# Loading four cache pages side by side: 32 partitions each, four consecutive rows per partition

## The chip, the cores and the metric

The kernel runs on one core of one Trainium2 chip, in float32. The metric is the device time of one execution in microseconds, lower is better; the figure given for a kernel is the median of its runs.

## What is computed

One layer of a hybrid decoder for two groups of tokens that share all weights: a prompt of 1024 tokens and 8 sample tokens, each with 2048 cached positions. A sample token's attention is the part that matters here. Its cache is paged: 16 pages of 128 rows, found through a page table, in two pools (a row of 256 values in `cache_ckv`, a row of 64 in `cache_krope`).

```python
past_ckv = cache_ckv[l, page_table].reshape(dec_b, past, KV_RANK)
past_kr = cache_krope[l, page_table].reshape(dec_b, past, QK_ROPE)
keys_ckv = jnp.concatenate([past_ckv, ckv], axis=1)
keys_kr = jnp.concatenate([past_kr, kr], axis=1)
o_lat = latent_attention(q_lat, q_rope, keys_ckv, keys_kr, mask_s)
...
# latent_attention: s = (q_lat . ckv + q_rope . kr) * SM_SCALE; p = softmax(s); o = p . ckv
...
# peer_block, for each token and each of 8 heads: the 16 best of 16384 experts
u = expert_u[experts]
v = expert_v[experts]
a = jax.nn.gelu(jnp.einsum('td,thkd->thk', x, u).astype(jnp.float32), approximate=False)
return jnp.einsum('thk,thkd->td', (g * a).astype(x.dtype), v)
```

All 2048 cached rows of a sample token are visible to it, so the softmax and the sum over keys don't depend on the order in which the keys are taken, as long as the scores and the values are in the same order.

## The kernel before

The prompt is cut into 8 tiles of 128 tokens; the sample tokens are a ninth, short tile. The kernel is a software pipeline over tiles. While the expert stage of tile `it` runs, the front stages (norm, projections, attention, output projection, expert selection) of tile `it + 1` run beside it. The expert stage has 32 groups of 4 slots. For each slot POOL gathers 128 rows of `expert_u` and of `expert_v` (4 KB a row, 512 KB a gather, line 1404) into rings of 8 slots, `u_ring` and `v_ring`; DVE takes the dot products with the u rows (`dot_group`, line 1275), ACT and DVE make weights of them, and PE adds the weighted v rows into `acc` (`v_group`, line 676). POOL refills a slot of `u_ring` when DVE has used it (`u_free`) and a slot of `v_ring` when PE has (`v_free`). The function `beside` spreads the front stages over the 32 groups.

In the last of these rounds the front stages are those of the sample tile. Among them are 36 stages called `pages`, two beside each group: the 16 pages of each of 8 sample tokens `b`, in quarters `q` of 4 pages (`QUARTERS` = 4, `QP` = 4). Stage `(b, q)` on PE does, in this order (`pages_stage`, lines 641 to 666): the scores of the quarter before (`page_scores`, lines 596 and 597), the transposes of this quarter's pages (`page_turn`, lines 617 and 618), small transposes of scores (line 609), and at `q` = 2 the weighted sum of the 16 pages of token `b - 1` (`page_values`, lines 634 to 637). ACT (line 887) and DVE (lines 1095 and 1096) copy the turned pages out of PSUM, and the next stage's scores wait for the copies.

A page lies row by row on the 128 partitions. Page `n` of token `b` is 256 columns of `ckv_rows` or `ckvT` (even `b`) or of `work` (odd `b`), and 64 columns of `w_ukT` or of the end of `work`. So there are two sets of buffers, one for even and one for odd tokens. SP loads the pages, two DMAs each:

```python
def load_page(b, n, what):
    page = sp.value_load(page_table_sb[0:1, b * NPAGES + n:b * NPAGES + n + 1], min_val=0,
                         max_val=a["cache_ckv"].shape[1] - 1)
    for dst, src in what:
        sp.dma_start(dst, a[src][0, bass.ds(page, 1)].rearrange("a k r -> k (a r)"))\
            .then_inc(pages_loaded[b % 2][n // QP], 16)
```

The `ckv` pages of token 0 are loaded early, its `krope` pages once the buffer of `w_ukT` is free. For every `b` of 2 and more SP first waits for `page_pv` = `b - 1` (line 375), which PE's `page_values(b - 2)` raises, then issues 16 times a `ckv` and a `krope` DMA. `page_turn` waits for a quarter's 8 DMAs at line 614. After the pages SP goes on with the weight pieces of the output and query projections.

Of the kernel before, what the change touches and what calls it, by code (L numbers as in the profile page):

```python
# [26 lines left out]
P = 128  # L27
# [3 lines left out]
TILES = SEQ // P  # L31
# [8 lines left out]
KV = 256  # L40
# [31 lines left out]
QP = NPAGES // QUARTERS  # L72
# [57 lines left out]
def build(nc, a, out):  # L130

    with ExitStack() as ctx:
        def sb(name, shape, dt=F32):
            return ctx.enter_context(nc.sbuf_tensor(name, shape, dt))
# [44 lines left out]
        work = sb("work", [P, 5 * D])  # L179
# [35 lines left out]
        prompt_keys = [ckv_rows[:, :, :], ckvT[:, :, :].rearrange("p c (n r) -> p (c n) r", r=KV)]  # L215
        pages_kr = [w_ukT[:, :, :].rearrange("p h (n r) -> p (h n) r", r=ROPE),
                    work[:, NPAGES * KV:NPAGES * (KV + ROPE)].rearrange("p (n r) -> p n r", r=ROPE)]

        def page_rows(b, n):
            if b % 2:  # L220
                return work[:, n * KV:(n + 1) * KV]
            return prompt_keys[n // TILES][:, n % TILES, :]

        pages_T = rows_next[:, :, :].rearrange("p a b -> p (a b)")[:, 0:3 * 512].rearrange("p (c k) -> p c k", c=3)

        XN2_PLACE = 3
# [57 lines left out]
        def _(sp):  # L284
# [12 lines left out]
            r = 0  # L297
            for name in ("g_mix_norm", "g_q", "g_kv", "g_attn_out", "g_conv_out"):
                n = a[name].shape[1] // P
# [48 lines left out]
            def load_page(b, n, what):  # L348
                page = sp.value_load(page_table_sb[0:1, b * NPAGES + n:b * NPAGES + n + 1], min_val=0,
                                     max_val=a["cache_ckv"].shape[1] - 1)  # L350
                for dst, src in what:
                    sp.dma_start(dst, a[src][0, bass.ds(page, 1)].rearrange("a k r -> k (a r)"))\
                        .then_inc(pages_loaded[b % 2][n // QP], 16)

            load_x(TILES, SB)
# [4 lines left out]
            sp.wait_ge(on.olat_kept, TILES * H)  # L360
            sp.wait_ge(on.pages_table_loaded, 16)
            for n in range(NPAGES):
                load_page(0, n, [(page_rows(0, n), "cache_ckv")])
            for k in range(3, N_IN + WR):
                load_w(TILES, k)

# [1 line left out]
                sp.wait_ge(event, TILES + 1)  # L368
            sp.wait_ge(on.conv_stored, 3 * 16)
            for n in range(NPAGES):  # L370
                load_page(0, n, [(pages_kr[0][:, n, :], "cache_krope")])
            for b in range(1, SB):

                if b >= 2:
                    sp.wait_ge(on.page_pv, b - 1)
                for n in range(NPAGES):
                    load_page(b, n, [(page_rows(b, n), "cache_ckv"), (pages_kr[b % 2][:, n, :], "cache_krope")])
            for k in range(N_IN + WR, PIECES):
                load_w(TILES, k)

# [1114 lines left out]
```

## Time and profile before

| | |
|---|---|
| median of 3 runs | 3814.37 us (3812.0 to 3823.43) |
| the profiled execution | 3814.72 us, span 3812.9 us from first to last instruction |
| mean granted TensorE clock | 0.849 of full speed |
| PE, DVE, ACT, POOL busy | 72%, 61%, 22%, 62% of the span |
| DMA packets | 371476, 1321.03 MB, mean 346 GB/s |
| POOL's gathers, share of 16 DMA engines | 74.6% |
| SP's and others' loads (q1), share | 15.5% |

A share is an average over stages that have different limits: through most of the kernel the 16 DMA engines are busy nearly all the time, and in the stretch with the page stages (from about 3299 to 3590 us) PE is. What an edit to the page loads is worth has to be read from that stretch. q0 is the queue of POOL's gathers, q1 that of the DMAs that SP issues.

### The profile page before, as it was taken

Reading aid. Unit: us, or ns where it says so; the run is one execution under the profiler, and the core shown is the slowest. Engines: PE = TensorE matmul, PEld = TensorE weight load, DVE = VectorE, ACT = ScalarE, POOL = GpSimd, SP = SyncE. Lnnn points to the kernel's source line nnn. Section 1 sums busy time; section 2 is a strip of 40 time slices with the busy share of each in tenths; the row PEclk is TensorE's granted clock in tenths of the full one; section 3 lists DMA queues with packets and bytes.
Section 4 is the critical chain, followed back from the end, with each engine's and each line's share of the span. In section 5 each row is a group of like instructions: output and inputs, shape, how many; then the busy total and the mean of one; then the engine's idle time right before and its main releaser. Section 6 shows DMA issues by size and latency. Waiting matters only on the chain.

```text
span 3812.9 us, 47535 instructions
## 1 busy us (share of the span) xinstructions
PE 2732.6 (72%) x13704; PEld 1540.8 (40%) x13704; DVE 2330.9 (61%) x5419; ACT 821.4 (22%) x2077; POOL 2345.4 (62%) x2071
## 2 busy tenths in 40 slices
PE   7738875687648875797559764887568765999874
PEld 5525442444324432444235432544244433633351
DVE  2384668555865577566865577566856586345464
ACT  1111311222122311232122212131123212122211
POOL 0027676667767675677667676777666775555542
PEclk9868987799878987898779887899789886799976
DMA  4249999999989999999989998999999999999884
GB/s 179 68 168 408 359 398 384 350 398 370 410 325 411 368 401 349 390 370 395 402 331 411 347 409 327 405 360 391 374 366 387 370 408 335 338 318 307 293 320 160
DMA packets 371476, 1321.03 MB, mean 346 GB/s; under 512 B 59397, under 2 KB 78383, under 8 KB 348137
## 3 DMA queue, kind: packets, MB, share of 16 engines
q0 software_dynamic: 297216, 1082.26, 74.6%
q1 hardware_dynamic: 70436, 229.74, 15.5%
q10 hardware_dynamic: 3524, 5.57, 0.4%
q8 instruction: 123, 2.02, 0.2%
q14 instruction: 177, 1.44, 0.1%
HBM read 1311.80 MB, written 5.62 MB: 346 GB/s over the span
## 4 chain that ended last, share of the span: by engine, by line
PE 33%; DVE 32%; DMA 14%; issue 12%; ACT 5%; POOL 2%; SPq 1%; DVEq 1%; ACTq 0%; POOLq 0%
DVE u_ring L1275 12%; PE acc L676 10%; DMA v_ring<-in_expert_v,pick_cur 6%; PE front L405 6%; DMA u_ring<-in_expert_u,pick_cur 4%; PE front L512 3%; PE front L533 3%; PE front L561 2%; ACT diag L925 2%; DVE sv L1166 2%; PE front L513 2%; DMA w_ring<-in_w_pieces 2%; DVE si_u L1167 2%; PE front L636 1%; DVE work L1166 1%
## 5 line engine op out<-in xcount | busy, mean ns | idle before, releaser
L1404 POOL DMA_INDIRECT v_ring<-in_expert_v,pick_cur x1024 | 1206.8, 1179 | 701.3 <-PE acc L676 431.7
L676 PE MATMUL acc<-v_ring,diag 128*64 128x512 f32 x4096 | 1172.9, 720 | 605.3 <-ACT diag L925 446.6
L1404 POOL DMA_INDIRECT u_ring<-in_expert_u,pick_cur x1024 | 1118.3, 1092 | 702.6 <-issue 291.3
L1275 DVE CUSTOM_DVE_ANT_0 u_ring<-u_ring,xn_cur 128x1024 f32<-128x1024 f32 x1024 | 1209.1, 1223 | 278.0 <-DMA u_ring<-in_expert_u,pick_cur 250.1
L676 PEld LDWEIGHTS acc<-v_ring,diag 128*64 128x64 f32 x4096 | 345.3, 163 | 1272.9 <-issue 685.2
L405 PE MATMUL front<-work,w_ring 128*128 128x128 f32 (+1 forms) x4896 | 607.3, 283 | 6.7 <-DVE work L1159 5.2
L405 PEld LDWEIGHTS front<-work,w_ring 128*128 128x128 f32 x4896 | 593.1, 202 | 41.8 <-issue 33.2
L918 ACT ACTIVATE gelu<-dots 128x4 f32<-128x4 f32 x256 | 52.6, 206 | 1867.2 <-DVE dots L1275 1866.4
L925 ACT ACTIVATE diag<-ident,wgt 128x64 f32<-128x64 f32 x1024 | 271.5, 336 | 124.6 <-DVE wgt L1281 123.1
L561 PE MATMUL front<-w_ring,work 128*128 128x256 f32 (+1 forms) x576 | 148.2, 422 | 79.2 <-DVE work L1134 66.6
L561 PEld LDWEIGHTS front<-w_ring,work 128*128 128x128 f32 (+1 forms) x576 | 115.6, 204 | 115.9 <-issue 62.4
L1166 DVE MAX8 sv<-work 128x8 f32<-128x128 f32 (+1 forms) x288 | 83.1, 289 | 120.5 <-ACT work L907 104.2
L533 PE MATMUL front<-work,ckv_rows 128*128 128x128 f32 x1024 | 135.2, 295 | 23.2 <-ACT work L871 23.2
L533 PEld LDWEIGHTS front<-work,ckv_rows 128*128 128x128 f32 x1024 | 129.3, 209 | 43.0 <-issue 42.0
L412 PE MATMUL front<-ident,work 128*128 128x128 f32 (+1 forms) x72 | 16.8, 408 | 176.9 <-DVE work L989 176.9
L512 PE MATMUL front<-ckvT,rows_next 128*128 128x512 f32 x256 | 125.2, 612 | 1.2 <-ACT rows_next L866 1.2
L918 ACT ACT_TABLE_LOAD x84 | 107.8, 1283 | 42.0 <-issue 38.0
L1095 DVE COPY rows_next<-front 128x512 f32<-128x512 f32 x32 | 22.1, 692 | 151.6 <-PE front L618 150.1
L1067 DVE SCALAR_TENSOR_TENSOR work<-low_keys,small,front 128x512 f32<-128x512 f32 x64 | 45.0, 745 | 102.6 <-PE front L513 102.6
L412 PEld LDWEIGHTS front<-ident,work 128*128 128x128 f32 (+1 forms) x72 | 13.5, 222 | 187.4 <-DVE work L989 187.4
L1143 DVE TENSOR_TENSOR rows_next<-front,x_t 128x512 f32<-128x512 f32 (+1 forms) x18 | 11.6, 685 | 126.0 <-PE front L561 126.0
L1167 DVE FIND_INDEX8 si_u<-sv,work 128x8 uint32<-128x128 f32 (+1 forms) x288 | 81.8, 284 | 2.7 <-issue 2.7
(241 smaller groups left out, 2475.3 us busy)
## 6 DMA issues: line engine op xcount, KB each, us to landing
w_ring<-in_w_pieces SPq DMA_DIRECT2D x180, 1024.0 KB
u_ring<-in_expert_u,pick_cur POOLq DMA_INDIRECT x1024, 12.3
v_ring<-in_expert_v,pick_cur POOLq DMA_INDIRECT x1024, 10.3
work<-in_cache_ckv SPq DMA_DIRECT2D x64, 128.0 KB, 4.8
w_ring<-in_w_pieces SPq DMA_DIRECT2D x9, 768.0 KB
x_t<-in_x_prompt SPq DMA_DIRECT2D x8, 512.0 KB
out_y_prompt<-work ACTq DMA_DIRECT2D x8, 512.0 KB
ckv_rows<-in_cache_ckv SPq DMA_DIRECT2D x32, 128.0 KB, 3.9
```

Source lines behind the costliest of these rows:

```text
L405: last = nc.tensor.matmul(dst, w[:, k, c0:c0 + m], xT[:, k * T:(k + 1) * T], start=(k == 0), stop=(k == DC - 1))
L512: nc.tensor.matmul(F[half][:, :], q_lat[:, c, h, :], ckvT[:, c, ks], start=(c == 0), stop=False)
L513: last = nc.tensor.matmul(F[half][:, :], q_ro[:, h, :], krT[:, ks], start=False, stop=True)
L533: last = nc.tensor.matmul(F[4][:, c * P:(c + 1) * P], ckv_rows[:, j, c * P:(c + 1) * P], W[1][:, j * P:(j + 1) * P], start=(j == 0), stop= ...
L561: last = nc.tensor.matmul(dst, W[2][:, k * T:(k + 1) * T], w[:, k, :], start=(k == 0), stop=(k == DC - 1))
L676: last = nc.tensor.matmul(acc[rows, half, :], diag[:, s % RING, :], v_ring[:, s % RING, half * 512:half * 512 + 512], start=False, stop=(s ...
L918: nc.scalar.activation(gelu[:, g * G:(g + 1) * G], dots[:, g * G:(g + 1) * G], ACT.Gelu).then_inc(on.gelu_done, 1)
L925: nc.scalar.activation(diag[:, s % RING, :], ident2[:], ACT.Copy, scale=wgt[:, s:s + 1]).then_inc(on.diag_made, 1)
L1166: own(v.max(best, scores), held=True)
L1167: last = v.max_index(index[:, 8 * r:8 * r + 8], best, scores)
L1275: v.tensor_tensor_reduce(u_ring[:, slot, :], u_ring[:, slot, :], xn2_cur[:, block_of(r), :], 1.0, 0.0, ALU.mult, ALU.add, dots[:, g * G + ...
L1404: pool.indirect_dma_start(ring[:, slot, :], None, a[table][0], bass.IndirectOffsetOnAxis(ap=pick, axis=0)).then_inc(loaded[slot], 16)
```

## The change

Four pages of a quarter lie side by side. Page `i` of a quarter takes partitions 32`i` to 32`i` + 31, and each of these holds four consecutive rows of the page, one behind the other, in the 1024 (`ckv`) or 256 (`krope`) columns that the quarter's four pages had before. A `ckv` load thus writes 32 runs of 4 KB where it wrote 128 of 1 KB, and a `krope` load 32 of 1 KB where it wrote 128 of 256 bytes. On the DRAM side both read a page, one contiguous block, as before. The addresses that a quarter's eight loads fill are the same as before.

```diff
+        def page_block(b, n):
+            q, i = divmod(n, QP)
+            part = slice(i * P // QP, (i + 1) * P // QP)
+            if b % 2:
+                return work[part, q * QP * KV:(q + 1) * QP * KV]
+            rows = prompt_keys[q * QP // TILES][part, q * QP % TILES:q * QP % TILES + QP, :]
+            return rows.rearrange("p n r -> p (n r)")
+
+        def kr_block(b, n):
+            q, i = divmod(n, QP)
+            return pages_kr[b % 2][i * P // QP:(i + 1) * P // QP, q * QP:(q + 1) * QP, :].rearrange("p n r -> p (n r)")
...
-                    sp.dma_start(dst, a[src][0, bass.ds(page, 1)].rearrange("a k r -> k (a r)"))\
+                    sp.dma_start(dst, a[src][0, bass.ds(page, 1)].rearrange("a (m j) r -> (a m) (j r)", j=QP))\
...
-                load_page(0, n, [(page_rows(0, n), "cache_ckv")])
+                load_page(0, n, [(page_block(0, n), "cache_ckv")])
...
-                load_page(0, n, [(pages_kr[0][:, n, :], "cache_krope")])
+                load_page(0, n, [(kr_block(0, n), "cache_krope")])
...
-                    load_page(b, n, [(page_rows(b, n), "cache_ckv"), (pages_kr[b % 2][:, n, :], "cache_krope")])
+                    load_page(b, n, [(page_block(b, n), "cache_ckv"), (kr_block(b, n), "cache_krope")])
```

PE's code is untouched. `page_rows(b, 4q + j)`, which the transposes and the weighted sum read, is now row 4m + j of page i on partition 32i + m: a permutation of the quarter's 512 keys that scores and values share. The number of instructions and their order are the same on every engine; only the shapes of the page DMAs differ (128x256 has become 32x1024, 128x64 has become 32x256).

## Rows read from the trace of the kernel before

**Rows 1.** The stretches view: busy us (x instructions), clock, DMA share, GB/s.

```profile
core 0: us, PE busy (x) PEld busy (x) DVE busy (x) ACT busy (x) POOL busy (x), PEclk, DMA share, GB/s
2400.00:2800.00 400.00, 275.40 (x1363) 153.16 (x1360) 266.04 (x605) 87.38 (x229) 276.78 (x245) 0.85 0.97 374
3300.00:3560.00 260.00, 242.82 (x1146) 95.11 (x1145) 120.90 (x262) 72.68 (x161) 150.83 (x121) 1.00 0.93 316
```

**Rows 2.** The view of waits, PE, 3300 to 3560 us: total us, times, longest.

```profile
PE front L596 <- DVE rows_next L1096: 13.2, 15, 1.0
PE front L617 <- DMA work<-in_cache_krope: 2.5, 2, 1.9
PE front L617 <- DMA w_ukT<-in_cache_krope: 1.1, 2, 0.7
```

**Rows 3.** The chain of waits, rounds of the page stages: start us, us, what.

```profile
3342.76 7.00 PE front L636 x32
...
3356.38 6.58 DMA w_ukT<-in_cache_krope
...
3379.25 7.00 PE front L636 x32
...
3392.90 5.97 DMA work<-in_cache_krope
...
3464.77 6.56 DMA work<-in_cache_krope
...
3538.22 7.10 DMA work<-in_cache_krope
...
3589.09 7.00 PE front L636 x32
```

**Rows 4.** The timeline, PE: page turns that found PE idle [idle before <-releaser].

```profile
3363.00 0.44 PE L617 MATMUL front<-ident,ckv_rows 128*128 128x128 f32 x2 [0.70 <-DMA w_ukT<-in_cache_krope]
...
3545.36 0.44 PE L617 MATMUL front<-ident,work 128*128 128x128 f32 x2 [1.88 <-DMA work<-in_cache_krope]
```

**Rows 5.** The timeline, SP queue: first two pages of a token, and one late issue.

```profile
3351.05 0.34 SPq L352 DMA_DIRECT2D ckv_rows<-in_cache_ckv  x1
...
3352.66 0.33 SPq L352 DMA_DIRECT2D ckv_rows<-in_cache_ckv  x1
...
3367.79 1.44 SPq L352 DMA_DIRECT2D w_ukT<-in_cache_krope  x1
```

**Rows 6.** The view of waits, SP queue, 3300 to 3560 us.

```profile
SPq L349 <- PE front L637: 60.3, 6, 14.2
```

**Rows 7.** The timeline, SP queue: a DMA of 16 partitions, at the start.

```profile
8.33 0.33 SPq L329 DMA_DIRECT2D u_ring<-in_state_conv  x1
```

**Rows 8.** Line 352 over the whole span: time from issue to landing.

```profile
DMA to landing us min/median/max: 1.8/4.5/15.6
```

**Rows 9.** The DMA view, 3300 to 3560 us: queues, then KB each, median us to landing.

```profile
q0 software_dynamic: 17413, 63.39, 68.5%
q1 hardware_dynamic: 33316, 18.42, 24.3%
...
v_ring<-in_expert_v,pick_cur POOLq DMA_INDIRECT x61, 6.7
u_ring<-in_expert_u,pick_cur POOLq DMA_INDIRECT x60, 6.1
```

**Rows 10.** The DMA view, 2400 to 2800 us, a stretch without pages.

```profile
q0 software_dynamic: 35469, 129.16, 84.4%
```

**Rows 11.** The view of waits, POOL, 3300 to 3560 us.

```profile
POOL u_ring L1404 <- DVE dots L1275: 48.8, 12, 5.5
POOL v_ring L1404 <- PE acc L676: 27.6, 13, 5.2
```

**Rows 12.** The DMA view, 3300 to 3340 us: the load of b = 1.

```profile
q0 software_dynamic: 3256, 11.83, 79.2%
...
work<-in_cache_ckv SPq DMA_DIRECT2D x16, 128.0 KB, 11.3
```

## The prediction

> **What bounds the kernel now.** First the stretches: through most of the run the DMA engines are the limit (share 0.97 from 2400 to 2800 us), but from 3300 to 3560 us, where seven of the eight sample tokens' pages are used, PE is busy for 242.8 of 260 us at full granted clock, and the DMA share is 0.93 [rows 1]. Then PE's waits in that stretch: 13.2 us behind DVE's copies of the turned pages, and 2.5 + 1.1 = 3.6 us behind page loads [rows 2]. 242.8 + 13.2 + 3.6 = 259.6 us of 260: PE never waits for an expert row there, nor for anything else. Third, the chain of waits shows how a page load reaches the end: the weighted sum of a token's pages (7.00 us, line 636) frees a buffer set, SP issues loads for the token after next, and the last of the first quarter's eight DMAs, a krope one, is issued at 3356.38 and lands 6.58 us later [rows 3]. The other rounds on the chain that have such a piece show 5.97, 6.56 and 7.10 us [rows 3]. A round takes (3589.09 - 3342.76) / 7 = 35.2 us [rows 3]. Of a landing of 6.58 us PE waited for 0.70, of the one of 7.10 for 1.88 [rows 4]; so PE's own work covers about 5.9 us of a landing (6.58 - 0.70), once 5.2 (7.10 - 1.88).
>
> SP is not the limit: a page costs it 3352.66 - 3351.05 = 1.61 us [rows 5], 16 pages 25.8 us of the 35.2, and it waited 60.3 us in six rounds for a buffer set [rows 6]. Some issues take longer (1.44 us where 0.33 is usual [rows 5]), so something at times holds SP back.
>
> **What the change removes, adds and moves.** No instruction is added, removed or moved on any engine; 128 ckv and 128 krope DMAs have another shape. PE's transposes and sums read the same addresses in the same shapes, so the 242.8 us of PE and the 13.2 us behind DVE stay. What can change is four things.
>
> (1) *Issue on SP.* A DMA of 16 partitions took 0.33 us to issue [rows 7], the pages' of 128 partitions 0.33 to 0.34 [rows 5]. I take 0.33 for 32 partitions too. Below that a gain is possible only from late issues like the 1.44 one, if those come from full queues (the number of rows to write falls to a quarter); it would show in landings' start, and for PE it is part of the 3.6 us.
>
> (2) *Time on the DMA engines.* Now SP's queue moves 18.42 MB in 24.3% of 260 us = 63.2 us, 3.43 us per MB; the gathers, whose rows are 4 KB, move 63.39 MB in 68.5% = 178.1 us, 2.81 us per MB [rows 9]; without pages beside them gathers take 84.4% of 400 us = 337.6 us for 129.16 MB, 2.61 us per MB [rows 10]. The new ckv rows have the gathers' size. At 2.81 the pages' load costs 18.42 x 2.81 = 51.8 us, at 2.61 48.1: 11.4 to 15.1 us less of engine time, some 5 points of the 93. It lies beside PE's work: PE waits for no gather there, and on POOL's side the gathers are held back by DVE (48.8 us) and by PE (27.6 us) [rows 11], not by DMA. A ring slot is filled again two groups, some 35 us, before it is used, and a gather lands in 6.1 to 6.7 us [rows 9]. So I cost this at nothing. If that cover were gone, it would be worth the 11 to 15 us (first rival).
>
> (3) *Landing.* The quickest of these DMAs landed in 1.8 us, the median in 4.5, the slowest in 15.6 [rows 8]; what lies between is time in line behind gathers' rows, since the two queues share the engines. Fewer and larger rows of a page stand in line among the gathers' 4 KB rows: a page's share of an engine is 2 + 2 rows instead of 8 + 8. The lower end is 1.8 us, where no stall is left; the upper end is worked out below as 11.3 us. The rows nearest to the new shape are the gathers', with 6.1 us for 128 rows of 4 KB per DMA, four times a page [rows 9]; a page should be quicker. I take about 4.5 us, the median now [rows 8]. All that is gained is PE's wait: at most 3.6 us, since the next thing that PE would wait for is its own queue.
>
> (4) *The loads that are issued while the DMA engines are full.* The pages of token 1 go out between 3300 and 3340 us with 79.2% gathers beside them and take 11.3 us (median) to land [rows 12]; they lead by more than that, because they have no buffer to wait for. Less engine time can only help there; doubled time would use up the lead, which belongs to the second rival. The ckv pages of token 0 are loaded far ahead of their use, hidden entirely, in a stretch where the DMA engines are full. There 16 ckv pages (2.1 MB) would save 2.1 x (3.43 - 2.81) = 1.3 us of a limit that binds; I leave it out of the sum and in the range.
>
> The sum: 0 (issue) + 0 (engine time) - 3.6 (PE's wait for landings) = -3.6 us. Made against the profiled execution, 3814.7 us, that is 3811.1 us. This execution lies within 0.4 us of the median of the runs shown, 3814.4, so the same figure serves for both. 0.3% of the time is 11.4 us, about what a measurement of this kernel can tell from no change; the three runs lie 11.4 us apart themselves.
>
> **The rule that speaks against the change.** The trace has no load that writes to 32 neighbouring partitions only. All rows of a page now go to a quarter of the partitions; if the way into a quarter is narrower than into all 128, a page's bytes take longer. From rows: of the mean landing on the chain, (6.58 + 5.97 + 6.56 + 7.10) / 4 = 6.55 us [rows 3], 1.8 us is what the quickest needed, and the rest, 4.75, is time in line and in transfer. Doubled, it is 1.8 + 9.5 = 11.3 us; from the median of the queue (4.5 - 1.8 = 2.7, doubled) 7.2 us. The middle of the two, 9.3, is 3.4 over the 5.9 that PE covers. That each page is issued 1.61 us after the last one [rows 5] while it holds an engine for only 3.43 us per MB x 0.16 MB = 0.56 us speaks for the lower end: a page whose time is doubled, 1.1 us, is still through before the next comes.
>
> The Trainium skill, page "SBUF — State Buffer", section "Door 1: The DMA port swizzle", says that the partitions 0 to 31 reach 8 of the 16 ports by which DMA writes, and gives 189 GB/s at 1 MiB for them against 328 for all 128; its summary asks for 128 partitions wherever a transfer is DMA-bound. By an estimate from that page, a page pair of 160 KB would take 0.87 us where it took 0.50, four of them 1.5 us more, so the landing would be 6.55 + 1.5 = 8.0 us and the sum +9 us, 3824, instead of -3.6. No row of this trace shows it.
>
> **Rivals.**
>
> *A. The DMA engines are the limit after all* (faster). At 0.93 they are nearly full, and a gap of 0.07 may be what any queue leaves. Then the 11.4 to 15.1 us of engine time come off the end: 3803 to 3800 us. Against it: 259.6 of 260 us on PE are explained without a gather [rows 2]. Chance 0.13, the unexplained included.
>
> *B. The way into 32 partitions is narrow* (slower). The place is PE's wait at the first quarter of tokens 2 to 7, six rounds; it decides from a landing of 5.9 + (11.4 + 3.6) / 6 = 8.4 us on. With 9.3 us each round loses 3.4: 6 x 3.4 - 3.6 = +17 us, 3832; with 11.3 us 6 x 5.4 - 3.6 = +29 us, 3844; with 7.2 us it is 6 x 1.3 - 3.6 = +4, which is no change. The same narrowing would also hold up the gathers that share those engines: SP's 24.3% doubled with the gathers' 68.5% makes 117% of the engines [rows 9], and the rings' lead of 35 us would have to carry 0.17 x 260 = 44 us of backlog, so the two prices are of one size. For it: the summed load leaves little room. Against it: doubling assumes that a page's rows never overlap with gathers' rows for other partitions. Chance 0.17.
>
> *C. The change doesn't shorten a landing*, because fixed latency and the gathers ahead in line make it up. Then PE's 3.6 us stay and the time is 3814.7. Chance 0.25; it is within 0.3%.
>
> **How the numbers follow.** The forecast, landings short enough that PE doesn't wait, has 0.45. With C it makes 0.70 for no change that can be measured; A gives faster 0.13, B slower 0.17. The predicted time is 3811. The range leaves out some 2 in 10: down to 3800, the far end of A, and up to 3834, which takes in B's middle case but not its worst.
>
> **What the changed profile would show.** Right: PE's waits of line 617 (then 631) on page DMAs fall from 3.6 us to under 1; the share of q1 from 3300 to 3560 us falls from 24.3% to some 20%, with well under half of the 33316 packets [rows 9]; the round stays near 35.2 us; PE busy stays 243 of 260 us. Wrong by A: rounds shorter than 34.7 us with PE's wait no more than 3.6 us shorter in sum, or line 676 that starts earlier elsewhere. Wrong by B: landings of the page loads of 8.4 us and more, waits of PE at line 617's successor in every round, a share of q1 over 30%, or gathers that land in well over 7 us with PE waiting for `v_ring`. Page DMAs that run on fewer engines would show as a longer landing at an unchanged or lower share of q1.

## The result, and the profile after

| | before | after |
|---|---|---|
| median of 36 runs each | 3812.43 us | 3824.08 us |
| ratio, 95% interval | | 1.0028 [1.0018, 1.0037] |
| the profiled execution | 3814.72 us, span 3812.9 | 3826.43 us, span 3824.6 |

The change costs 0.28% by the ratio, 11.65 us by the two medians and 11.7 us by the two spans. The time lies in the range of the prediction (3800 to 3834), but the forecast was 3.6 us faster: the sign is wrong.

The stretches view from 3300 to 3560 us (start:end and length, then busy us of PE, PEld, DVE, ACT and POOL, PE's clock, DMA share, GB/s), to be read against [rows 1]:

```profile
3300.00:3560.00 260.00, 235.75 (x1110) 93.71 (x1112) 115.22 (x249) 67.56 (x151) 140.19 (x116) 0.99 1.01 303
```

PE did 7.1 us less work in the same 260 us, and the DMA engines, which the prediction wanted to relieve, went from 0.93 to 1.01 while they moved 303 GB/s instead of 316. More engine time for fewer bytes: that fits a way that has become narrower, and e10 below tests it. PE's waits in the same stretch, to be read against [rows 2]:

```profile
PE front L610 <- DVE rows_next L1110: 12.4, 14, 1.0
PE front L631 <- DMA w_ukT<-in_cache_krope: 6.9, 5, 2.6
PE front L631 <- DMA work<-in_cache_krope: 6.0, 5, 1.9
```

The waits behind page loads are 12.9 us where they were 3.6, and come ten times instead of four. Line 631 is the turn of a page, 617 before. One of the ten, 2.58 us, is the very first page turn, before any round; the nine in the rounds are 10.3 us. The DMA view of the stretch (queues: packets, MB, share; then tiles: count, KB each, median us to landing), against [rows 9]:

```profile
q0 software_dynamic: 16764, 61.07, 74.0%
q1 hardware_dynamic: 10549, 17.44, 26.2%
...
ckvT<-in_cache_ckv SPq DMA_DIRECT2D x24, 128.0 KB, 6.6
...
work<-in_cache_krope SPq DMA_DIRECT2D x58, 32.0 KB, 7.3
v_ring<-in_expert_v,pick_cur POOLq DMA_INDIRECT x58, 11.7
u_ring<-in_expert_u,pick_cur POOLq DMA_INDIRECT x58, 10.6
```

The packets of q1 fell from 33316 to 10549, as the change says, and its share rose all the same, from 24.3% for 18.42 MB to 26.2% for 17.44 MB. The gathers, whose code is untouched, rose from 2.81 us per MB to 0.740 x 260 / 61.07 = 3.15, and land in 10.6 and 11.7 us instead of 6.1 and 6.7. A page load lands in 6 to 7 us; the line of all page loads, against [rows 8]:

```profile
DMA to landing us min/median/max: 2.0/6.9/10.0
```

The median is 6.9 us where it was 4.5. The two aren't quite alike: the trace gives a landing for 192 of the 256 page DMAs here and for only 64 of them before. And the landings didn't get longer everywhere. The 11.3 us of [rows 12] are the four `ckv` pages of token 1's last quarter, the only ones of token 1 with a landing in that trace; the same four took 8.9 us after the change, while the gathers issued from 3300 to 3340 us rose from 7.2 and 7.6 to 9.9 and 11.8 us. In that full line the fewer, longer rows got the page through sooner, and the gathers later.

The chain of waits through five rounds (start us, us, what; line 650 is the weighted sum, 636 before), against [rows 3]:

```profile
3344.91 7.00 PE front L650 x32
...
3370.96 8.80 DMA w_ukT<-in_cache_krope
3379.80 0.44 PE front L631 x2
...
3382.04 7.00 PE front L650 x32
...
3408.52 10.36 DMA work<-in_cache_krope
...
3421.16 7.00 PE front L650 x32
...
3435.01 6.70 DMA w_ukT<-in_cache_krope
...
3458.01 7.00 PE front L650 x32
...
3484.51 9.86 DMA work<-in_cache_krope
...
3496.65 7.00 PE front L650 x32
...
3510.36 7.76 DMA w_ukT<-in_cache_krope
...
3535.93 7.00 PE front L650 x32
```

Rounds take 37.1, 39.1, 36.9, 38.6 and 39.3 us. The reader is to look at how long after the weighted sum each load was issued. 13.8 us (3435.01 - 3421.16 = 13.85) is the last load of the *first* quarter, the only place that the prediction looked at. 26.05 us (3370.96 - 3344.91) is the last load of the *third* quarter, and it is on the chain three times in five. Its pages are turned right before the next weighted sum: 3379.80 the turn, 3382.04 the sum.

PE waited at both places. Two turns of the second round and one of the fifth, in the timeline of PE:

```profile
3403.51 0.44 PE L631 MATMUL front<-ident,work 128*128 128x128 f32 x2 [1.93 <-DMA work<-in_cache_krope]
...
3418.93 0.44 PE L631 MATMUL front<-ident,work 128*128 128x128 f32 x2 [1.34 <-DMA work<-in_cache_krope]
...
3518.16 0.69 PE L631 MATMUL front<-ident,ckv_rows 128*128 128x128 f32 x2 [1.98 <-DMA w_ukT<-in_cache_krope]
```

At the first quarter PE waited 0.99, 1.93, 1.06, 1.45 and 1.98 us in the five rounds, 7.4 us together; at the third quarter 0.28, 1.34 and 1.05 us more, in the rounds whose chain goes that way. The fifth round has a second cost. A turn took 0.69 us there instead of 0.44 after the 1.98 us of waiting: the granted clock was 0.77 from 3516 to 3520 us and 0.87 to 3526. That is the 1.3 us by which the 39.3 us are longer than PE's own 35.97 (e6 below) and the wait.

The third quarter was on the chain of the kernel before too, once, in a round that the prediction's rows leave out:

```profile
3487.62 7.00 PE front L636 x32
...
3515.88 5.79 DMA w_ukT<-in_cache_krope
...
3523.95 7.00 PE front L636 x32
```

This load was issued 28.3 us after the weighted sum and landed at 3521.67, just as PE came to turn its pages 2.2 us before the next sum. So in that round the path that the change made longer had no room left before the change.

**Where the 11.7 us of span arise.** From the first page turn (3299.22 before, 3301.37 after) to the last weighted sum (3589.09, 3601.26): 289.9 and 299.9 us, +10.0. Around the early load of token 0's pages, from its first issue (3132.91, 3126.59) to DVE's last sum of that expert tile (3186.74, 3184.12): 53.8 and 57.5 us, +3.7. Between the two, from that sum to the first turn, 112.5 and 117.25 us; before them -6.3 us, in code that the change doesn't touch; the tail is 0.5 us shorter. The last three make -2.0 together. The +4.8 between can't be laid to the change: of the kernels below, one with token 0's pages row by row (e14) took 116.9 us there, and one with them in quarters (e15) 112.8. Nor can the 2.58 us that PE waits at the first turn in this execution, since kernels with all pages row by row waited there from 0 to 3.2 us. Of the +10.0 us the first six rounds hold +8.1 (227.0 against 218.9) and the last round +1.9 (29.4 against 27.5). The last round can't be laid to the change either: it is 27.5 us in e3, which has the change's form, and 29.3 in e12, which has the old one.

The early load is best seen in the line of GB/s in 40 slices, 3126 to 3160 us. Before:

```profile
GB/s 414 395 424 405 405 410 419 405 422 407 407 417 411 393 372 380 412 398 386 395 395 389 405 398 388 407 388 392 402 384 400 390 404 395 399 383 406 393 392 399
```

After:

```profile
GB/s 405 431 412 402 407 403 388 304 265 241 289 280 275 260 270 299 280 270 270 280 275 260 265 294 280 270 265 270 313 323 424 400 405 429 400 400 419 410 400 414
...
q0 software_dynamic: 2313, 8.42, 73.8%
q1 hardware_dynamic: 1072, 2.89, 29.4%
...
v_ring<-in_expert_v,pick_cur POOLq DMA_INDIRECT x8, 26.2
```

The engines are full in both, but for some 19 us the rate is 275 GB/s instead of 400: 19 x (1 - 275 / 400) = 6 us at most, of a limit that binds. A gather landed in 26.2 us there, 18.2 before.

### The profile page after: what moved, and what is told of

The parts are those of the page before. It is cut to its first block, busy times and chain, and to the rows that moved or that the text cites. A ratio compares the mean times of both kernels' runs of the same rounds, so it can differ in the third digit from the quotient of the medians.

```text
span 3824.6 us, 47535 instructions
## 1 busy us (share of the span) xinstructions
PE 2741.7 (72%) x13704; PEld 1544.7 (40%) x13704; DVE 2333.1 (61%) x5419; ACT 821.2 (21%) x2077; POOL 2325.3 (61%) x2071
## 4 chain that ended last, share of the span: by engine, by line
PE 33%; DVE 31%; DMA 15%; issue 12%; ACT 5%; POOL 2%; SPq 2%; DVEq 1%; ACTq 0%; POOLq 0%
DVE u_ring L1289 12%; PE acc L690 10%; DMA v_ring<-in_expert_v,pick_cur 7%; PE front L419 6%; DMA u_ring<-in_expert_u,pick_cur 4%; PE front L526 3%; PE front L575 2%; PE front L547 2%; ACT diag L939 2%; DVE sv L1180 2%; PE front L527 2%; DMA w_ring<-in_w_pieces 2%; DVE si_u L1181 2%; PE front L650 1%; DVE work L1180 1%
## 5 line engine op out<-in xcount | busy, mean ns | idle before, releaser
L575 PEld LDWEIGHTS front<-w_ring,work 128*128 128x128 f32 (+1 forms) x576 | 116.9, 206 | 115.8 <-issue 61.4
## 6 DMA issues: line engine op xcount, KB each, us to landing
u_ring<-in_expert_u,pick_cur POOLq DMA_INDIRECT x1024, 11.7
v_ring<-in_expert_v,pick_cur POOLq DMA_INDIRECT x1024, 11.2
```

Of the source, the lines that this page charges most:

```text
L575: last = nc.tensor.matmul(dst, W[2][:, k * T:(k + 1) * T], w[:, k, :], start=(k == 0), stop=(k == DC - 1))
```

## The experiments

Three theories. **N**: the way into 32 neighbouring partitions is narrow, and a load through it holds up the loads of other queues too. **L**: it is not where the rows go but their length, 4 KB instead of 1 KB, that makes a page stand in line longer. **S**: a page round has two paths of almost equal length, PE's own work, and SP's issue of twelve pages with a landing behind it; so what lengthens the second costs in full, and what shortens it gives the loss back. Ratios are to the kernel before on the same chip, with the 95% interval.

**e1_every4th.** Rows of 4 KB as in the change, but page `i` on the partitions `i`, `i` + 4, ... 

```diff
-            part = slice(i * P // QP, (i + 1) * P // QP)
+            part = slice(i, P, QP)
...
-            return pages_kr[b % 2][i * P // QP:(i + 1) * P // QP, q * QP:(q + 1) * QP, :].rearrange("p n r -> p (n r)")
+            return pages_kr[b % 2][i:P:QP, q * QP:(q + 1) * QP, :].rearrange("p n r -> p (n r)")
```

> The change as made, but page i of a quarter lies on every fourth partition (i, i + 4, ...) instead of on 32 neighbours; the rows written are still 32 of 4 KB and 32 of 1 KB. Theory N (narrow way: 32 neighbouring partitions are reached by fewer ways in, and DMA engines hold each other up): the loss goes. Landing of page loads median 4.5 us or less (6.9 in the change), gathers in the page stretch land in 6 to 7 us (10.6 to 11.7), PE waits for pages 3.6 us or less (12.9), the DMA rate while token 0's ckv pages load is 380 GB/s or more (about 270), ratio to before 0.998 to 1.000. Theory L (long rows: SP's rows of 4 KB take turns with the gathers' one for one, whatever their partitions): everything as in the change, ratio 1.003.

Measured 1.0031 [1.0013, 1.0049], no better than the change. Theory N alone had expected the loss to go, and it didn't. But the trace says that the two are slow in different ways. The rate beside the early load stays between 390 and 424 GB/s, gathers land in 5.8 and 7.2 us, the landings on the chain are 5.0 to 5.5 us with two of 7.2, and the DMA share is 0.85: everything that N and L speak of is mended with rows of 4 KB, so their length alone isn't the cause. What is new is SP's issue (count, then min/median/max ns of one):

```profile
L366 SPq DMA_DIRECT2D work<-in_cache_ckv x64: 480/481/1160, 3304.1 to 3566.4; - x64
```

0.48 us where the change takes 0.316. Twice 0.16 us more a page, over twelve pages, is 3.8 us on SP's path, and the rounds take 37.5 to 38.2 us from the second on. Why an issue for spread partitions takes longer isn't settled.

**e2_quarter_small.** The partitions of the change, with the row length of before: 128 rows of 1 KB on 32 neighbours.

```diff
-...rearrange("a (m j) r -> (a m) (j r)", j=QP)
+...rearrange("a (j m) r -> (a m) j r", j=QP)
```

> 32 neighbouring partitions per page as in the change, but a partition's four rows are rows m, m + 32, m + 64, m + 96 of the page, so that each DMA again writes 128 rows of 1 KB (256 bytes for krope). Theory N: as slow as the change or slower, ratio 1.003 to 1.006, page landing 6.9 us or more, token 0's load at 270 GB/s or less. Theory L: as before, ratio 0.999 to 1.001, landing 4.5 us.

Measured 1.0089 [1.0061, 1.0117], with e9 the worst of the layouts: 277 GB/s from 3300 to 3560 us, landings 1.9/6.9/21.7 us, PE behind page loads for 23.0 us. The rows are as long as before and only their places differ, so the 32 neighbours hurt. With e1 this speaks for N and against L. Two things N didn't expect. Beside the early load the rate is some 304 to 370 GB/s, better than the change's 241 to 304; and some 14 us are lost at token 1, where a load of the third quarter took 19.7 us to land, so that the first weighted sum came 57.4 us after the first turn instead of 43.5. Why it took so long isn't settled.

**e3_token0_rows.** The change with token 0's pages row by row as before.

> The change, but token 0's 16 pages are loaded row by row on 128 partitions as before; tokens 1 to 7 keep the new form. In the profiles the change lost about 10 us between the first page turn and the last weighted sum, and some 2 to 5 us before, where token 0's ckv pages load beside full DMA engines. If that early loss is real, this kernel loses 2 to 5 us less than the change: ratio 1.0015 to 1.0025, and the DMA rate in that load is back at 390 to 400 GB/s. If all the loss is PE's wait in the page stages, the ratio stays at 1.003.

Measured 1.0025 [1.0008, 1.0042]. From 3126 to 3160 us the rate is 394 GB/s again; 12.6 us of PE's waits for pages stay. The early load's part is too small for the total to show it; the piece by piece reading is given at e15. The six rounds took 232.3 us here and 227.0 in the change, though tokens 2 to 7 are loaded alike: single executions differ by some 5 us in this sum, and one pair of them doesn't measure it well.

**e4_alternate.** The change with a quarter's pages loaded in the order 0, 2, 1, 3, so that two loads in a row go to different halves of the partitions.

> The change, but SP loads a quarter's pages in the order 0, 2, 1, 3, so that consecutive pages go to different halves of the partitions (0 to 63, 64 to 127). If each half has its own ways in (theory N in the form of the Trainium skill's page on SBUF), consecutive pages no longer meet: page landing 0.5 to 1.5 us shorter than the change's 6.9, token 0's load at 300 GB/s or more, ratio 1.000 to 1.002. If a page meets only itself or the gathers (N with the collision inside one page), or theory L holds, nothing changes: 1.003.

Measured 1.0014 [0.9996, 1.0032], 3820.47 us: between the two kernels, and its interval includes 1 and the change's 1.0028 as well. Landings were 1.8/6.3/10.0 us, PE's waits for pages 9.1 us (12.9), yet beside the early load the rate was 251 to 294 GB/s, as bad as the change's, and the six rounds took 227.3 us, as in the change. Inconclusive on the total; the trace shows no gain but the shorter landings.

**e5, e6, e7: page numbers read ahead.** A page costs SP 1.57 us in the change, of which two issues are 0.63; with the number read before, a page costs 1.0 us (e5), so more than half of the rest was reading it. These kernels read a token's 16 numbers before the wait for the buffer: the change (e5), the kernel before (e6) and the layout of e1 (e7).

```diff
+                numbers = [page_number(b, n) for n in range(NPAGES)]
                 if b >= 2:
                     sp.wait_ge(on.page_pv, b - 1)
                 for n in range(NPAGES):
-                    load_page(b, n, [...])
+                    load_page(b, n, [...], numbers[n])
```

> The change, but SP reads the 16 page numbers of tokens 1 to 7 before it waits for the buffer set, in the some 10 us that it idles, so that a page costs it about 1.1 us instead of 1.57 after the wait. Theory S (a round has two paths of nearly equal length: PE's own work, 35 to 36 us, and weighted sum 7.5 + SP's issue of the first 12 pages + landing of the last krope DMA + turning and score transposes 2.7 us; in the change 7.5 + 18.8 + 8.8 to 10.4 + 2.7 = 38 to 39): the SP path falls by 12 x 0.45 = 5.4 us a round and PE's work is the limit again, so PE's waits for pages (12.9 us) fall under 4 us and 7 to 10 of the 12 us are won back: ratio 0.9995 to 1.001. Theory N alone (the loss is the DMA engines' lost rate, gathers included): the same rate is lost, ratio 1.002 to 1.003; landings may even grow, since pages come faster.

> The kernel before with the page numbers read ahead in the same way. Theory S: the SP path, 7.5 + 19.3 + 5.5 to 6.5 + 2.7 = 35 to 36 us, is as long as PE's, so the gain is PE's present wait for pages and no more: PE waits 0 to 1 us instead of 3.6, ratio 0.998 to 1.000. Otherwise 1.000.

> Pages on every fourth partition (first experiment) with the page numbers read ahead. There SP needed 0.48 us for a DMA instead of 0.32, a page 1.90 us. Theory S with N: the first experiment's loss is SP's longer issue (22.8 us for 12 pages with landings of only 5.1 us), so with 1.4 us a page the SP path is 7.5 + 17 + 5.1 + 2.7 = 32 us, PE waits for no page, and the gathers land in 6 to 7 us: ratio 0.997 to 0.9995, the fastest of all. Theory L: 1.003.

Measured 1.0029 [1.0017, 1.0041], 0.9998 [0.9983, 1.0013] and 1.0003 [0.999, 1.0017]. In all three the rounds fell: to 35.95 to 35.97 us in e6 and e7, in all of the first six, and to 35.96, 36.1, 36.0, 36.0, 36.3 and 37.0 in e5. So 35.97 us is PE's own work in a round, and S holds. The totals didn't follow, and the traces show a mistake in the edit: token 1 has no buffer to wait for, so reading its numbers first only delays it. In e5 its first page went out at 3321.1 instead of 3311.9 us, PE waited 4.9 us for it, and the first weighted sum came 50.7 us after the first turn instead of 43.5. e6 and e7 have the same mistake: PE waited 3.6 and 3.2 us there, and the first sum came after 48.8 and 49.8 us.

**e8_before_slow_sp.** The kernel before with each page's number read twice (for `b` >= 1): SP is slower, the DMAs are the same.

> The kernel before, with each page number of tokens 1 to 7 read twice: 0.45 to 0.5 us more of SP for a page, nothing else. Theory S: the SP path grows by 12 x 0.48 = 5.7 us a round, of which nearly nothing is hidden: rounds of 41 us, 6 gated rounds, +28 to +35 us, ratio 1.007 to 1.009. If SP had the 10 us a round of slack that its wait for the buffer set seems to show, the ratio would be 1.000.

Measured 1.0112 [1.0093, 1.0132], 40 us, more than the 28 to 35 expected. The chain:

```profile
3382.80 9.62 PE front L639 x32
...
3419.23 4.12 DMA work<-in_cache_krope
...
3427.36 9.53 PE front L639 x32
```

Landings on the chain are short (3.75 to 4.44 us), and yet rounds take 42.2 to 44.6 us; a page costs SP 2.18 us instead of 1.61. Not all of the 40 us is SP's. Four of the six weighted sums that open these rounds took 9.4 to 9.6 us instead of 7.00, each after a wait of PE of 2.8 to 3.2 us for a page. After the one that ended at 3423.4 us the granted clock was 0.50, the lower of its two levels, up to 3427 us, and 0.73 in the mean over the sum, 3427 to 3437; the kernel before had 1.00 at its sums. That is some 10 us in the rounds; without it a round is 5.4 us longer than before, for 12 x 0.57 = 6.8 us more of issue. The first round, whose sum took 7.00 us, says the same: 42.65 us against 36.49. (The sixth sum took 7.00 us too, after a wait of 3.1 us, so such a wait doesn't always come with a lower clock.) SP waited some 60 us for buffers in the kernel before [rows 6], 10 us a round, and little of it was slack.

**e9_halves.** Two pages side by side on 64 partitions each, rows of 2 KB.

> Two pages side by side on 64 neighbouring partitions each, two rows (2 KB; krope 512 bytes) per partition, order of pages unchanged. If a half of the partitions has only the ways in of a quarter (the Trainium skill's rule), the DMA rate in token 0's load stays at 270 to 310 GB/s and the gathers land in 10 us and more: ratio 1.002 to 1.003. If the way in widens with the partitions, the rate is 340 GB/s or more and the ratio 1.000 to 1.001.

Measured 1.0088 [1.0062, 1.0114], far more than either expectation. In the page stretch 281 GB/s, 0.47 us an issue, landings on the chain of 7.0 to 8.7 us after the first, the first five rounds some 40.7 us each. Beside token 0's load the rate is 282 to 342 GB/s, a little better than the change's, and the gathers of the page stretch land in 7.7 and 7.9 us, not in 10 and more. So it has both ills, the longer issue in full and the narrower way in a milder form.

**e10_forms_alone.** A program of its own that computes nothing of the reference: 16 `ckv` page loads in each of six forms, first alone, then beside loads of 512 KB from POOL onto all partitions.

> No part of the reference is computed. SP loads 16 ckv pages back to back in six forms (row by row on 128 partitions; 64; 32 neighbours in the order 0, 1, 2, 3; the same in the order 0, 2, 1, 3; every fourth partition; 32 neighbours with 1 KB rows), waits for all, and goes on to the next form; first alone, then beside a stream of 512 KB loads of 4 KB rows from POOL. Theory N alone: 128 partitions are limited by SP's issue (0.37 us a page, some 350 GB/s), 32 neighbours and 64 by the ways in, 180 to 220 GB/s; alternating halves more than that, 250 or more, if two pages can then go in side by side; every fourth by its longer issue (0.5 us), 260. Beside the stream the sum of both stays near 400 GB/s for 128 partitions and every fourth, and falls to some 300 for neighbours. Theory L: all forms with 4 KB rows alike.

The stretches view, inside each of the twelve loads (start:end, length, POOL, clock, DMA share, GB/s). In order: whole page on 128 partitions; halves; quarters as in the change; quarters in alternating order; every fourth partition; quarters with rows of 1 KB. First the six alone, then the six beside the stream:

```profile
3.00:10.00 7.00, 0.00 (x0) 1.00 0.83 253
13.00:22.00 9.00, 0.00 (x0) 1.00 0.68 201
25.00:32.00 7.00, 0.00 (x0) 1.00 0.98 235
36.00:43.00 7.00, 0.00 (x0) 1.00 0.80 263
46.00:55.00 9.00, 0.00 (x0) 1.00 0.64 198
58.00:65.00 7.00, 0.00 (x0) 1.00 1.02 241
74.00:86.00 12.00, 4.22 (x8) 1.00 1.04 401
114.00:130.00 16.00, 3.70 (x7) 1.00 1.04 313
162.00:174.00 12.00, 2.26 (x5) 1.00 1.04 269
210.00:222.00 12.00, 1.68 (x4) 1.00 1.03 270
253.00:265.00 12.00, 3.17 (x6) 1.00 1.03 414
293.00:305.00 12.00, 3.60 (x7) 1.00 1.03 346
```

Alone, the issue limits most of them: an issue takes 0.42 to 0.43 us for whole pages and quarters and 0.59 to 0.60 for halves and every fourth partition, hence the 201 and 198 GB/s of these two at shares of 0.68 and 0.64. The quarters are another case: they keep the engines busy 0.98 of the time for 235 GB/s (expected were 180 to 220), the whole pages 0.83 for 253. Beside a stream the quarters pull *everything* down to 269 GB/s, against 401 for whole pages and 414 for every fourth partition. The same 32 rows of 4 KB give 269 or 414 GB/s by where they go: N is shown, and L as a cause of its own falls. Length matters only on top of a narrow way: on neighbours rows of 4 KB give 269 GB/s and rows of 1 KB 346, on all partitions 414 and 401. Alternating the halves helps alone (share 0.80) and not at all beside a stream (270). A page's own landing beside the stream is another matter, as at token 1 above, in the median 15.3 us for whole pages, 11.2 for quarters, 6.4 for every fourth partition.

The Trainium skill, page "SBUF — State Buffer", section "Door 1: The DMA port swizzle", gives 189 GB/s for the partitions 0 to 31 against 328 for all, a ratio of 0.58; beside a stream, in which only part of the bytes are the pages', the runs show 269 / 401 = 0.67. So the rule and the runs agree in kind. The page also says that 64 partitions have about the bandwidth of 32; beside a stream they had 313 against 269 GB/s, and there the measurement decides.

**e11, e12, e13: read ahead, for tokens 2 to 7 only.** As e5 to e7, without their mistake (`numbers` only for `b` >= 2). 

> Reading all page numbers ahead (fifth experiment) brought the change's rounds from 38.2 back to 36.0 us, but token 1, which has no buffer to wait for, then got its first page 10 us later and PE waited 4.9 us for it. Here the numbers are read ahead for tokens 2 to 7 only. Theory S + N: that 4.9 us goes, the rounds stay at 36 to 36.3, what is left is the loss beside token 0's load and the first turn: ratio 1.0005 to 1.0018, 5 to 9 us less than the change. If the loss comes from the gathers' longer landing and not from PE's waits for pages, the ratio stays at 1.0028.

> The kernel before with the numbers read ahead for tokens 2 to 7 only. Theory S: PE's 3.6 us of waits for pages go (under 0.5 us left), rounds of 35.97 us, ratio 0.9985 to 0.9995. Nothing more can be won by faster page loads.

> Pages on every fourth partition, page numbers of tokens 2 to 7 read ahead. The stream test showed this form leaves the DMA rate alone (414 GB/s beside a stream, 401 row by row). Theory S + N: SP path 7.5 + 17 + 5.1 + 2.7 = 32 us, rounds of 35.97 us, no wait of PE for a page of tokens 2 to 7, no loss beside token 0's load; 0 to 4 us faster than the kernel before, ratio 0.998 to 1.000.

e11, the change: 1.0008 [0.999, 1.0026]. The first six rounds take 222.8 us (227.0 in the change, 218.9 in the kernel before, 6 x 35.97 = 215.8 with no wait at all), so shortening SP's path gives back half of what the change lost there, though the way is as narrow as in the change. In the two other kernels with the change's form and the numbers ahead the six rounds took 217.3 us (e5) and 220.9 (e14), so it is half or more. Not all of it: pages that are issued faster stand in line behind each other, and the landings on the chain are 9.0 to 15.6 us now. The gathers in the DMA view, and PE's waits for pages (line 636 is the turn here):

```profile
v_ring<-in_expert_v,pick_cur POOLq DMA_INDIRECT x60, 14.8
u_ring<-in_expert_u,pick_cur POOLq DMA_INDIRECT x58, 14.4
```

```profile
PE front L636 <- DMA work<-in_cache_krope: 3.9, 5, 1.7
PE front L636 <- DMA w_ukT<-in_cache_krope: 3.9, 5, 1.7
```

Gathers take more than twice the time of before to land, and PE doesn't wait for them: the rings' lead covers it in this stretch.

e12, the kernel before: 0.9991 [0.9973, 1.0009], no difference that can be told; rounds of 37.7 and then 35.96 us, the first longer because its weighted sum took 8.71 us instead of 7.00 (one of its twelve runs took 6253 us, unexplained; the median is 3812.96). e13, every fourth partition: 0.9982 [0.9968, 0.9997], 3810.77 us, the lowest ratio of all and just faster than the kernel before by its interval. That is thin: one interval among fifteen can miss 1 by so little by chance, and e7, with the same rounds, had 1.0003. The rounds are the firmer evidence. Every one of its first six rounds takes 35.96 to 35.97 us, its chain of waits holds no page load there, and its only wait for pages in the stretch is one of 3.6 us at the very first turn:

```profile
3383.01 7.00 PE front L655 x32
...
3418.98 7.00 PE front L655 x32
...
3454.94 7.00 PE front L655 x32
```

```profile
PE front L636 <- DMA w_ukT<-in_cache_krope: 3.6, 1, 3.6
```

It issues as slowly as e1 (0.472 us), so e1's loss was the issue path, as said there.

**e14_both_mended.** The change, read ahead as in e11, token 0 row by row as in e3. **e15_before_token0_quarters.** The kernel before with only token 0's pages in quarters.

> The change with the page numbers of tokens 2 to 7 read ahead and token 0 loaded row by row. If the change's loss is the rounds' wait plus the loss beside token 0's load and nothing else, nearly all is mended: ratio 0.999 to 1.001, 1 to 4 us under the version with the numbers ahead alone (1.0008), and token 0's load runs at 390 GB/s or more. If the gathers' longer landing (14 us) costs by itself, the ratio stays at 1.001 or more.

> The kernel before with only token 0's pages in quarters of the partitions. In the profile of the change the DMA rate in that load is 270 to 310 GB/s instead of 400 for some 22 us, and a gather issued then took 26 us to land. If this reaches the end it costs 22 x (1 - 290 / 400) = 6 us at most, less what is won back where PE is the limit: ratio 1.0005 to 1.0015. If PE's stages after it absorb it: 1.000.

Measured 1.0002 [0.9987, 1.0016] and 1.0011 [0.9995, 1.0026]. Neither differs from the kernel before; as totals they can't separate 3 us. e14 does differ from the change (1.0028 [1.0018, 1.0037]), but reading ahead is a gain that the kernel before could have too, so this isn't the change's loss alone taken back. But the stretch around the early load can be compared over all the profiled kernels, from its first issue to DVE's last sum of the tile. Quarters with 4 KB rows (the change, e4, e5, e11, e15): 57.5, 57.8, 57.2, 57.2, 56.6 us, mean 57.3. Row by row (before, e3, e6, e8, e12, e14): 53.8, 55.5, 53.8, 54.0, 55.3, 53.8, mean 54.4. Every fourth (e1, e7, e13): 55.4, 53.8, 53.6. The quarters overlap with neither of the others: 4 KB rows in quarters cost 2.9 us there. With halves (e9) it was 57.3 too; with 1 KB rows in quarters (e2) 54.9, no cost that one execution can show. The six rounds can be compared in the same way, over the kernels that don't read ahead: row by row 218.9 and 222.4 us (before, e15), quarters 227.0, 232.3 and 227.3 (the change, e3, e4), means 8.2 us apart and without overlap. 8.2 + 2.9 = 11.1 us of the 11.65.

## Why the prediction was wrong, point by point

- *PE's own work stays.* Right: 35.97 us a round in before and change alike, once no load holds it (e5, e6).
- *(1) Issue on SP, 0.33 us.* Right: 0.316. Nothing was gained by it that the total shows.
- *(2) Time on the DMA engines, 11 to 15 us less.* Wrong in sign: q1 took 0.262 x 260 / 17.44 = 3.91 us per MB where it had taken 3.43, and the gathers 3.15 where they had taken 2.81. It took the gathers' price per MB for the pages' because their rows have the same length; but gathers spread over 128 partitions and pages no longer do (e10: 269 against 414 GB/s for the same rows). Row length was the wrong likeness to choose by. It was costed at nothing for its cover, so this did not enter the sum; but it was the reason for expecting (3) to be short.
- *(3) Landing, 4.5 us taken.* **This is the step that failed.** The median was 6.9, and the five landings on the chain have a mean of (8.80 + 10.36 + 6.70 + 9.86 + 7.76) / 5 = 8.70 us. So the term of the sum, -3.6 us of PE's waits, was +6.7 in the rounds (3.6 before, 10.3 after). The 4.5 was no forecast of a shorter landing either: it is the queue's median of before, at which PE waited the 3.6 us, while what PE waits for are the landings on the chain, 6.55 us in the mean of the prediction's rows. The prediction had the bound for the longer one (9.3 us in its middle case) and chose the lower end, by the argument that a page of doubled time is through before the next comes. That argument left out the gathers in the same line, which are slowed too.
- *PE covers 5.9 us of a landing.* Right for the first quarter, where the change's waits were 7.4 of 10.3 us. From the chain after: 13.85 us to the issue, 16.3 from the landing (3441.71) to the next sum (3458.01); 35.97 - 13.85 - 16.3 = 5.8 us. What was missed is the **third quarter**, which has its own bound: 26.05 us to the issue, 2.24 from the turn to the sum, and 35.97 - 26.05 - 2.24 = 7.7 us for the landing. Twelve pages at 1.61 instead of 1.57 us make it 7.2 before, where landings on the chain were 5.8 to 7.1: just under, and once, after late issues, with nothing to spare (3515.88). With 8.8, 10.4 and 9.9 us it is over by 1 to 3 us, and it is what three of five rounds show; PE's waits there, beyond those at the first quarter, were 2.7 us. The round of 35.2 us was a misreading too: it is the mean with the short last round of 27.5, and the six rounds in which SP has a buffer to wait for take 36.5. "SP is not the limit", read from its 25.8 of 35.2 us and from its 60.3 us of waiting, was wrong: SP waits for the weighted sum, and then the next sum waits for SP (e8: 0.57 us more a page made a round 5.4 us longer, the lower clock left out).
- *(4) Token 0's pages, "hidden entirely".* Wrong: the pages were, the gathers beside them were not. In a stretch where the DMA engines are the limit, the load took bandwidth from what is waited for: +2.9 us, where the prediction expected -1.3 and left it out. For token 1 it was right: its last quarter's `ckv` pages landed in 8.9 us instead of 11.3, and PE waited for none of token 1's pages.
- *Rival A*, a gain of DMA time: fell, there was none to gain in this form. *Rival C*: fell, the landings on the chain got longer. *Rival B*, the narrow way: right in its mechanism and in its signs (gathers at well over 7 us, landings on the chain over 8.4 us), except that the share of q1 stayed under 30% and PE didn't wait for the rings in the page rounds. It was to decide from a landing of 8.4 us, and the mean on the chain is 8.70. Its price of +17 us in the rounds was too high against 8. The way to it differed too: engine time per MB rose by 14% for pages and 12% for gathers, not to double. The estimate from the Trainium skill, page "SBUF — State Buffer", section "Door 1: The DMA port swizzle" (a landing of 8.0 us, +9 us), came nearer than any case of the text, in part by luck, since it knew neither the third quarter nor the early load.
- The sum by what was measured, by the groups at e15: the six rounds +8.2 (+8.1 in this pair of executions: five rounds 191.0 us against 181.2, the sixth 36.0 against 37.7) and the early load +2.9 (+3.7 in this pair), +11.1 against -3.6 forecast.

What stays open: why an issue takes 0.47 us for spread partitions or for 64 of them; why short rows on neighbours (e2) disturb the stream less and yet gave the slower kernel; whether the stretch between the early load and the first page turn, which differs by some 5 us from kernel to kernel, hides a small part of the change; and that the two causes are sized from single executions, two to six a group, which the totals can't check to 3 us.

## What to carry to other kernels

An engine that waits long for a buffer has no slack if the next thing in the loop waits for what it issues afterwards: follow the loop from the release, through the issue of *every* load that is needed before the next release, and compare that path with the busy engine's own. Keep small loads spread over all partitions while other traffic fills the DMA engines, and judge a layout by its rate beside that traffic, not alone. Work that depends on no buffer, such as reading indices, goes before the wait, but only where there is a wait.

## What was not expected of the hardware

- A load onto 32 neighbouring partitions slows loads of another queue onto all partitions: 269 GB/s in sum against 401, at an engine share of 1.04 in both.
- 32 partitions spread by four have the full rate (414 GB/s), but each issue on SP takes 0.47 to 0.48 us instead of 0.32; 64 neighbours cost 0.47 too.
- Alternating between the halves of the partitions lowers the share alone from 0.98 to 0.80 and does nothing beside a stream (270 against 269 GB/s).
- In a full line the page with fewer, longer rows lands sooner, even on neighbours (in the median 11.2 against 15.3 us beside the stream, 8.9 against 11.3 for token 1's last quarter), while the loads beside it get slower.
- With neighbours, 128 rows of 1 KB disturb the stream less (346 GB/s) than 32 rows of 4 KB (269), and yet gave the slower kernel.
